# Expert layers of a two-block transformer kernel: 64 of 256 tokens taken from gathered rows, the other 192 against stationary weights

## The chip, the core and the metric

The kernel runs on one core of a Trainium2 chip. A core has TensorE (PE; its weight loads are shown as PEld), VectorE (DVE), ScalarE (ACT), GpSimd (POOL) and SyncE (SP), which run their own instruction streams and meet at semaphores. Sixteen DMA engines move data between DRAM and the on-chip memory. The metric is the device time of one execution in microseconds.

## The reference

Two transformer blocks over 256 tokens of width 2048. Each ends in an expert layer ("PEER") with 16,384 experts of one row each in an up matrix `u_emb` and a down matrix `v_emb`. Eight heads pick 16 experts each, so a token has 128 picks:

```
expert = top-16 of 256 pair sums, per head        # 8 heads x 16 picks per token
g      = softmax(top_s)
a      = gelu(u_emb[expert] . x)                  # one dot product per pick
out    = sum over picks of (g * a) * v_emb[expert]
```

All values are float32. Around the two expert layers stand attention, projections, an mLSTM and an S5 layer, which the change leaves alone.

## The kernel before, in words

The expert layer is computed densely: every token against all 16,384 experts, with the gates of experts that a token did not pick at zero. A float32 matrix is split into a rounded part (`w_hi`) and a rest (`w_lo`), the activations too (`act_hl`), and each product is three matmuls in a reduced float32 format (`fp32r`): high by high, low by high, high by low. An expert stage is 128 tiles of 1 MB. For a tile SP loads two halves of 512 KB into `raw` (four slots, so two tiles), ACT casts them to `w_hi` (L2128), DVE subtracts to get `w_lo` (L2452), PE multiplies. `w_hi` and `w_lo` hold one tile, in four quarters that are handed back by the semaphore `quarter_used`.

- Stages `u1`, `u2` (the up stages): the activations of 128 tokens are the stationary operand, 512 experts stream through (L464 to L466). A tile is 4 quarters x 2 token blocks x 3 = 24 matmuls of 512 columns. In the last half of the stage 64 groups of gate matmuls (`hot`, L455, four of 256 columns each) build the dense gate table `gate_e` out of one-hot matrices that DVE makes (L804 to L808). The activations go to DRAM (`acts_mid`) and return turned.
- Stages `v1`, `v2` (the down stages): the weighted activations (`gate_e` times activation, POOL, L2394) are stationary, 512 of the 2048 output columns stream (L523 to L525). One eighth of the output (512 columns of one token block) is left out of the dense work and is made from gathered rows instead: 32 `quad` steps per stage (L533). A tile is 21 matmuls of 512 columns. At the end PE turns the result by transposes (L546).

The routing (`choose`, DVE) runs between the tiles of the up stage. The S5 tables are made by DVE and ACT between the tiles of `v1`. The order of the work on each engine is written out in the code; `Fori` loops run over groups of tiles.

Of the kernel before, what the change touches and what calls it, by code (L numbers as in the profile page):

```python
# [24 lines left out]
EXP_TILE, SLOTS_TILE = 52, 56  # L25
HOT_DVE, HOT_PE, HOT_ACT, GROUPS = 57, 58, 60, 64
UP_GROUPS = 32
PICKED = 512
QUADS, QUAD_SLOTS = 32, 3
# [21 lines left out]
def tile_bases():  # L51

    base, evac, b, e = {}, {}, 0, 0
    for name, n in STAGES:
        base[name], evac[name] = b, e
        b += n
        e += {"v": 0, "u": n // 2, "g": n // 2, "b": 0}.get(name[0], n)
    return base, evac


def pick_tile(k):

    return 3 + k * 7 // 15


def quad_tile(q):

    return pick_tile(8 * q + 11) + 2


PICKS = [("rows", 0, j) for j in range(4)]
for quad_before in range(QUADS):
    PICKS += [("rows", quad_before + 1, j) for j in range(4)] if quad_before + 1 < QUADS else []
    PICKS += [("acts", quad_before, j) for j in range(4)]
PICKS_AFTER = [[pick for k, pick in enumerate(PICKS) if pick_tile(k) == i] for i in range(128)]
QUADS_AFTER = [[q for q in range(QUADS) if quad_tile(q) == i] for i in range(128)]
# [35 lines left out]
def build_two_blocks(nc, a):  # L112
# [3 lines left out]
    with ExitStack() as ctx:  # L116
# [22 lines left out]
        slots = sb("slots", [P, 3, T])  # L139
        scratch = sb("scratch", [P, 8, T])  # L140
# [3 lines left out]
        acts_mid = nc.dram_tensor("acts_mid", [UP_GROUPS, QT, 4, P, P], F32, kind="Internal").ap()  # L144
# [4 lines left out]
        def flat(lo, hi):  # L149
# [4 lines left out]
        (c_n1, c_mlstm, c_n2, c_fin2, c_bias, c_half_pi, c_pair, c_eight, c_d) = (  # L154
            cols[:, lo:hi] for lo, hi in ((57, 73), (73, 81), (81, 97), (97, 113), (113, 114), (114, 115), (115, 117), (117, 125), (125, 133)))
# [4 lines left out]
        acts_at = nc.sbuf_base  # L160
        up_acts = sb("up_acts", [P, QT, 512])
        slot_at = nc.sbuf_base
        slot_hot = sb("slot_hot", [P, 8, P], F32R)
        gate_at = nc.sbuf_base
        gate_hot = sb("gate_hot", [P, 8, 2, P], F32R)
        last_acts = nc.alloc_sbuf_tensor_at("sb_last_acts", [P, QT, 512], F32, offset=slot_at).ap()
        acts_blocks = [scratch[:, 4:8, :].rearrange("p a b -> p (a b)"), up_acts.rearrange("p t c -> p (t c)")]
# [245 lines left out]
        def experts(pe, blk, split_of, gemm):  # L413
# [76 lines left out]
            for j in range(4):  # L490
                up_tile(1, j)
# [2407 lines left out]
```

## Time and profile before

| | us |
|---|---|
| median of 3 runs (4019.29 to 4020.09) | 4019.5 |
| span of the profiled execution, first to last instruction | 4015.3 |
| PE busy in the span | 3961.1 (99%) |
| DVE busy | 3285.0 (82%) |
| ACT busy | 2211.8 (55%) |
| POOL busy | 1104.6 (28%) |
| DMA traffic | 899.44 MB, 224 GB/s on average |

The profiled execution has no time of its own beside its span; the median of the runs stands 4.2 us above the span. Matmuls are pipelined: a row gives the time from its start to its modelled end, so the distance between the starts of two matmuls is what one costs. The granted clock is 0.999 over the span, which is the 2.4 GHz level.

### The profile page before, as it was taken

The page shows a single profiled execution, that of the slowest core. Times are in us where ns is not written, and L with a number is a line of the kernel's source. Part 1 is how long each engine was busy: PE and PEld are TensorE (multiplying, and loading weights), DVE is VectorE, ACT ScalarE, POOL GpSimd, SP SyncE. Part 2 cuts the span into 40 slices and gives each one's busy share as a digit, 9 for nine tenths or more (in the row PEclk, how much of TensorE's full clock was granted, in tenths as well). Part 3 has the DMA queues.
Part 4 walks back from the last instruction along what each step waited for, and adds up shares of the span by engine and source line. Part 5 has one row for each costly group of instructions (what it writes and reads, how often), then busy time and mean ns, then how long its engine had stood idle before and what let it go on. Part 6 is the DMA issues. An engine that isn't in the chain of part 4 may idle for free.

```text
span 4015.3 us, 67806 instructions
## 1 busy us (share of the span) xinstructions
PE 3961.1 (99%) x21108; PEld 3330.9 (83%) x21108; DVE 3285.0 (82%) x5720; ACT 2211.8 (55%) x3915; POOL 1104.6 (28%) x1021
## 2 busy tenths in 40 slices
PE   8999999999999999999999999999999999999998
PEld 8978899888888877777789899988888887777776
DVE  6467677986999877999879987688699997777786
ACT  5445544555666655555564465455556665555555
POOL 4100010000122256666630002000012225666663
PEclk9999999999999999999999999999999999999999
DMA  6534665677666688898875544666766668888885
GB/s 224 178 113 142 200 177 192 211 219 214 202 200 198 199 299 288 284 330 309 307 242 183 180 157 153 200 199 213 219 200 199 199 201 280 292 288 304 287 288 189
DMA packets 319525, 899.44 MB, mean 224 GB/s; under 512 B 38256, under 2 KB 105584, under 8 KB 316016
## 3 DMA queue, kind: packets, MB, share of 16 engines
q1 hardware_dynamic: 285728, 812.75, 62.0%
q0 software_dynamic: 28672, 67.27, 5.2%
q10 hardware_dynamic: 4944, 17.06, 1.2%
q8 instruction: 107, 1.75, 0.2%
q14 instruction: 74, 0.61, 0.0%
HBM read 846.61 MB, written 50.33 MB: 223 GB/s over the span
## 4 chain that ended last, share of the span: by engine, by line
PE 89%; DVE 7%; ACT 1%; DMA 1%; issue 1%; DVEq 0%; ACTq 0%; SPq 0%
PE psum L464 12%; PE psum L466 11%; PE psum L465 11%; PE psum L523 9%; PE psum L525 9%; PE psum L524 9%; PE psum L1847 5%; PE psum L1848 5%; PE psum L1849 5%; DVE sb_w_lo L2452 3%; PE psum L2039 2%; PE psum L2041 2%; PE psum L2040 2%; PE psum L455 2%; PE psum L533 1%; DMA sb_raw<-in_v 1%
## 5 line engine op out<-in xcount | busy, mean ns | idle before, releaser
L2128 ACT CAST sb_w_hi<-sb_raw 128x512 fp32r<-128x512 f32 x2736 | 1692.9, 622 | 1531.8 <-PE psum L525 502.9
L2452 DVE TENSOR_TENSOR sb_w_lo<-sb_raw,sb_w_hi 128x512 fp32r<-128x512 f32 x2736 | 1918.5, 734 | 658.1 <-ACT sb_w_hi L2128 650.1
L464 PE MATMUL psum<-sb_w_hi,sb_act_hl 128*128 128x512 f32 x2048 | 800.0, 391 | 0.3
L466 PE MATMUL psum<-sb_w_lo,sb_act_hl 128*128 128x512 f32 x2048 | 799.1, 390 | 0.0
L465 PE MATMUL psum<-sb_w_hi,sb_act_hl 128*128 128x512 f32 x2048 | 798.3, 390 | 0.0
L523 PE MATMUL psum<-sb_w_hi,sb_act_hl 128*128 128x512 f32 x1792 | 708.1, 395 | 9.6 <-DVE sb_w_lo L2452 9.0
L525 PE MATMUL psum<-sb_w_hi,sb_act_hl 128*128 128x512 f32 x1792 | 698.5, 390 | 0.0
L524 PE MATMUL psum<-sb_w_lo,sb_act_hl 128*128 128x512 f32 x1792 | 698.2, 390 | 0.0
L2385 POOL TENSOR_TENSOR sb_work<-sb_scratch,sb_work 128x512 f32 x128 | 173.8, 1358 | 1389.0 <-ACT sb_scratch L597 1389.0
L1847 PE MATMUL psum<-sb_act_hl,sb_w_hi 128*128 128x256 f32 x1488 | 429.0, 288 | 26.9 <-DVE sb_w_lo L2452 13.8
L523 PEld LDWEIGHTS psum<-sb_w_hi,sb_act_hl 128*128 128x128 f32 x1792 | 336.3, 188 | 141.2 <-issue 73.8
L464 PEld LDWEIGHTS psum<-sb_w_hi,sb_act_hl 128*128 128x128 f32 x2048 | 384.6, 188 | 81.4 <-DVE sb_w_lo L2452 6.1
L466 PEld LDWEIGHTS psum<-sb_w_lo,sb_act_hl 128*128 128x128 f32 x2048 | 384.6, 188 | 80.3
L465 PEld LDWEIGHTS psum<-sb_w_hi,sb_act_hl 128*128 128x128 f32 x2048 | 384.8, 188 | 74.2
L1848 PE MATMUL psum<-sb_act_hl,sb_w_hi 128*128 128x256 f32 x1488 | 423.1, 284 | 0.0
L1849 PE MATMUL psum<-sb_act_hl,sb_w_lo 128*128 128x256 f32 x1488 | 423.0, 284 | 0.0
L525 PEld LDWEIGHTS psum<-sb_w_hi,sb_act_hl 128*128 128x128 f32 x1792 | 336.5, 188 | 71.3
L524 PEld LDWEIGHTS psum<-sb_w_lo,sb_act_hl 128*128 128x128 f32 x1792 | 336.7, 188 | 66.8
L2407 POOL DMA_INDIRECT sb_picked<-in_picked_v,sb_slots x256 | 284.1, 1110 | 318.1 <-PE psum L533 271.6
L1847 PEld LDWEIGHTS psum<-sb_act_hl,sb_w_hi 128*128 128x128 f32 x1488 | 287.4, 193 | 32.8 <-issue 16.7
L2414 POOL DMA_INDIRECT sb_picked_acts<-acts_mid,sb_slots x256 | 293.4, 1146 | 59.4 <-issue 53.2
L1848 PEld LDWEIGHTS psum<-sb_act_hl,sb_w_hi 128*128 128x128 f32 x1488 | 287.4, 193 | 0.5
(396 smaller groups left out, 4825.4 us busy)
## 6 DMA issues: line engine op xcount, KB each, us to landing
sb_raw<-in_u SPq DMA_DIRECT2D x512, 512.0 KB, 4.1
sb_raw<-in_v SPq DMA_DIRECT2D x512, 512.0 KB, 5.1
sb_raw<-in_w_z SPq DMA_DIRECT2D x82, 512.0 KB, 4.2
sb_raw<-in_w_gates SPq DMA_DIRECT2D x64, 512.0 KB, 3.7
acts_mid<-sb_up_acts SPq DMA_DIRECT2D x124, 256.0 KB, 5.1
sb_raw<-in_w_proj SPq DMA_DIRECT2D x56, 512.0 KB, 4.2
sb_raw<-in_w_q SPq DMA_DIRECT2D x48, 512.0 KB, 3.9
sb_raw<-in_w_branch SPq DMA_DIRECT2D x32, 512.0 KB, 4.0
```

What stands on the lines that cost most here:

```text
L464: pe.matmul(ps, h, w_hi[:, c, :], start=k == 0, stop=False)
L465: pe.matmul(ps, l, w_hi[:, c, :], start=False, stop=False)
L466: return pe.matmul(ps, h, w_lo[:, c, :], start=False, stop=k == 15)
L523: pe.matmul(ps, c_h, w_hi[:, c, :], start=first, stop=False, skip_group_check=True)
L524: pe.matmul(ps, c_h, w_lo[:, c, :], start=False, stop=False, skip_group_check=True)
L525: mm = pe.matmul(ps, c_l, w_hi[:, c, :], start=False, stop=False, skip_group_check=True)
L1847: pe.matmul(ps, w_h, hi[:, k, :], start=start and kk == 0, stop=False)
L1848: pe.matmul(ps, w_h, lo[:, k, :], start=False, stop=False)
L1849: mm = pe.matmul(ps, w_l, hi[:, k, :], start=False, stop=stop and kk == 3)
L2128: act.copy(w_hi[:, c, :], raw[:, 2 * par + c // 2, (c % 2) * 512:(c % 2) * 512 + 512]).then_inc(hi_ready, 1)
L2414: pool.indirect_dma_start(picked_acts[:, at:at + 1], None, acts_flat, bass.IndirectOffsetOnAxis(ap=act_index[:, at:at + 1], axis=0)).then_ ...
L2452: dve.tensor_tensor(w_lo[:, c, :], raw[:, 2 * par + c // 2, (c % 2) * 512:(c % 2) * 512 + 512], w_hi[:, c, :].bitcast(F32), ALU.subtract). ...
```

## The change

The last 64 tokens of the second token block ("own" tokens) leave the dense work of both stages. Their 64 x 128 picks are gathered in 64 steps per matrix: each step fetches 128 rows of 2048 floats (1 MB) by an indirect DMA of POOL, and DVE takes a dot product with the token's row (`dot`) or adds the weighted row to a sum (`add_row`). Four partial sums per token are added up by PE at the end (`add_own`). The other 192 tokens stay dense, now with the weights stationary: a tile of 128 experts is 16 blocks x 3 matmuls of 192 columns, in both stages. `w_hi`/`w_lo` get a second buffer in each stage, and casts and subtractions take 1024 columns at a time. The gates are no longer built by one-hot matmuls. POOL scatters them by indirect DMAs with addition into DRAM tables that were cleared early on (`gates_mid`, 24 MB in all), 256 scatters per block in four independent regions, and SP reads them back, eight DMAs for each four tiles of the down stage. The result of the down stage comes out already turned, so the transposes at its end fall away, as do the `acts_mid` round trip and the quads.

```diff
+OWN, GROUP, PARTS = 64, 32, 4
+OTHERS = T - OWN
+COLUMNS = 32
+OWN_STEPS = OWN * COLUMNS // GROUP
+REGIONS, LANES = 4, 8
+WIDTH = [32, 16]
...
+def dot_tile(k):
+
+    return ROUTE_STEPS + 4 + (2 * k if k < ROUTE_STEPS else 2 * ROUTE_STEPS + (k - ROUTE_STEPS) * 7 // 6)
...
-            def up_products(j, c, t, bank):
-                ps, k = psum[:, bank + t, :], 4 * j + c
-                h, l = (act_hl[:, k, lo + t * P:lo + t * P + P] for lo in (0, T))
-                pe.matmul(ps, h, w_hi[:, c, :], start=k == 0, stop=False)
-                pe.matmul(ps, l, w_hi[:, c, :], start=False, stop=False)
-                return pe.matmul(ps, h, w_lo[:, c, :], start=False, stop=k == 15)
...
+            def up_tile(i, k, wait=True, chunks=()):
+                hi, lo = up_ring[k % 2]
+                if wait:
+                    pe.wait_ge(tile_out, i + (e - 3))
+                ps = psum[:, 4 + k, 0:OTHERS]
+                for c in range(4):
+                    if chunks:
+                        pe.wait_ge(*chunks[c])
+                    if c % 2 == 0:
+                        pe.wait_ge(lo_ready, (i + b) * 4 + (c + 2))
+                    for kk in range(4):
+                        n = 4 * c + kk
+                        pe.matmul(ps, hi[:, c, kk * P:kk * P + P], up_h[:, n, :], start=n == 0, stop=False)
+                        pe.matmul(ps, hi[:, c, kk * P:kk * P + P], up_l[:, n, :], start=False, stop=False)
+                        mm = pe.matmul(ps, lo[:, c, kk * P:kk * P + P], up_h[:, n, :], start=False, stop=n == 15)
+                    mm.then_inc(quarter_used, 1)
+
+            def repeat_rows(g):
+
+                for n in range(4):
+                    if g:
+                        pe.wait_ge(rows_copied, 8 * (blk - 1) + n + 1)
+                    for kk in range(4):
+                        for s in range(PARTS):
+                            mm = pe.matmul(psum[GROUP * s:GROUP * s + GROUP, n, kk * P:kk * P + P],
+                                           own_h[:, 4 * n + kk, GROUP * g:GROUP * g + GROUP], ident, start=True, stop=True)
+                    mm.then_inc(rows_turned_own, 1)
...
+            def add_own():
+
+                pe.wait_ge(sum_done, OWN_STEPS * blk)
+                for g in range(2):
+                    for k in range(KT):
+                        at = (k % 2) * T + OTHERS + GROUP * g
+                        mm = pe.matmul(psum[:, k // 2, at:at + GROUP], own_sums[g][:, k * P:k * P + P], c_same, start=False, stop=False, skip_group_check=True)
+                mm.then_inc(own_spread, 1)
...
+            def dot(k):
+                dve.wait_ge(row_in[k % 3], rows_before(blk, k % 3) + 16 * (k // 3 + 1))
...
+                dve.scalar_tensor_tensor(row, row, 1.0, own_rows[k // COLUMNS], ALU.mult, ALU.mult,
+                                         accum_out=own_dot[:, k:k + 1]).then_inc(dot_done, 1)
...
+                tiles(sp, 0, 128, load_up)
                 load_down(0, 0)
                 load_down(1, 1)
...
+                for r in range(REGIONS):
+                    sp.wait_ge(gate_in[r], 16 * 64 * blk)
+                gates_come(0, 0)
+                sp.wait_ge(quarter_used, 4 * b)
+                gates_come(1, 1)
...
+                def scatter(t, n):
+
+                    turn, r = divmod(n, REGIONS)
+                    pair, lane = divmod(turn, LANES)
+                    at, some = t * P + 32 * pair + LANES * r + lane, slice(0, 4 * WIDTH[t])
+                    before = 64 * blk + 32 * (1 - t) + turn
+                    if before:
+                        pool.wait_ge(gate_in[r], 16 * before)
+                    pool.indirect_dma_start(gates_mid[blk][t][r], bass.IndirectOffsetOnAxis(ap=index_t[some, at:at + 1], axis=0), gate_t[some, at:at + 1], None,
+                                            compute_op=ALU.add).then_inc(gate_in[r], 16)
...
+                pool.wait_ge(gates_cleared, GATES_CLEARED)
+                pool.wait_ge(index_made, 2 * blk + 1)
+                for n in range(128):
+                    scatter(1, n)
+                    if n >= 8 and n % 8 == 0:
+                        fetch_up(fetched)
+                        fetched += 1
```

What this does to PE's stream is seen in an up stage. Before, around the first gate matmuls (`sb_gate_hot`), the experts' columns stream past stationary activations:

```order
L464 MATMUL psum<-sb_w_hi,sb_act_hl 128x512
L465 MATMUL psum<-sb_w_hi,sb_act_hl 128x512
L466 MATMUL psum<-sb_w_lo,sb_act_hl 128x512
L455 MATMUL psum<-sb_gate_hot,sb_slot_hot 128x256 x4
L464 MATMUL psum<-sb_w_hi,sb_act_hl 128x512
L465 MATMUL psum<-sb_w_hi,sb_act_hl 128x512
L466 MATMUL psum<-sb_w_lo,sb_act_hl 128x512
```

In the changed program PE stands at the border of the first two up tiles as follows (`sb_up_both` holds the activations of the 192 tokens, `sb_up_hi` and `sb_up_lo` are the second weight buffer):

```order
L465 MATMUL psum<-sb_up_both,sb_w_hi 128x192
L466 MATMUL psum<-sb_up_both,sb_w_hi 128x192
L467 MATMUL psum<-sb_up_both,sb_w_lo 128x192
L465 MATMUL psum<-sb_up_both,sb_up_hi 128x192
L466 MATMUL psum<-sb_up_both,sb_up_hi 128x192
L467 MATMUL psum<-sb_up_both,sb_up_lo 128x192
```

The operands have changed places (the moving one is named first, the stationary one second), each matmul has 192 columns in place of 512, a tile has 48 of them in place of 24, and no gate matmuls stand between them.

The queue of SP at the passage from the up stage to the down stage was (`acts_mid` is the DRAM copy of the activations, names in brackets are the semaphores waited for):

```order
L1681 DMA sb_scratch<-acts_mid 128x2x512 [waits acts_stored1,acts_stored0,hot_ready]
L1736 DMA sb_raw<-in_v 128x1024 [waits lo_ready] x4
L1681 DMA sb_up_acts<-acts_mid 128x2x512 [waits acts_stored0,acts_stored1]
L1736 DMA sb_raw<-in_v 128x1024 [waits lo_ready] x2
L1672 DMA acts_mid<-sb_last_acts 128x4x128 [waits tile_out] x2
L1736 DMA sb_raw<-in_v 128x1024 [waits lo_ready] x4
```

In the changed program it is, up to the ninth gate load:

```order
L1667 DMA sb_raw<-in_v 128x1024 [waits lo_ready] x4
L1677 DMA sb_scratch<-gates_0_0 128x128 [waits gate_in2,gate_in3,gate_in1,gate_in0]
L1677 DMA sb_scratch<-gates_0_1 128x128
L1677 DMA sb_scratch<-gates_0_2 128x128
L1677 DMA sb_scratch<-gates_0_3 128x128
L1677 DMA sb_scratch<-gates_1_0 128x64
L1677 DMA sb_scratch<-gates_1_1 128x64
L1677 DMA sb_scratch<-gates_1_2 128x64
L1677 DMA sb_scratch<-gates_1_3 128x64
L1677 DMA sb_misc<-gates_0_0 128x128 [waits quarter_used]
```

Behind the loads of the first two down tiles SP now waits for all scatters of the block (`gate_in0` to `gate_in3`), then for the last up tile on PE (`quarter_used`), and the loads of the third down tile stand seven gate loads behind the last row.

POOL's queue in an up stage, where it had only additions to the gate table, now holds scatters, with a row fetch (`in_rows_u`) after each eight:

```order
L2324 DMA gates_1_0<-sb_slots 262656x1 [waits gate_in0]
L2324 DMA gates_1_1<-sb_slots 262656x1 [waits gate_in1]
L2324 DMA gates_1_2<-sb_slots 262656x1 [waits gate_in2]
L2324 DMA gates_1_3<-sb_slots 262656x1 [waits gate_in3]
L2324 DMA gates_1_0<-sb_slots 262656x1 [waits gate_in0]
L2333 DMA sb_work<-in_rows_u,sb_slots 128x2048 [waits quarter_used,own_indexed]
```

Each scatter waits for the one before it in its region, so at most four are under way.

## Rows read from the trace of the kernel before

**Rows 1.** Stages by window: us, busy per engine (instructions), clock, DMA share, GB/s

```profile
691.00:1422.00 731.00, 730.85 (x3337) 607.25 (x3337) 648.50 (x1185) 420.09 (x711) 89.49 (x67) 1.00 0.66 206
1422.00:2084.00 662.00, 654.19 (x2946) 505.39 (x2946) 568.56 (x1001) 380.82 (x682) 415.49 (x382) 1.00 0.86 297
2610.00:3341.00 731.00, 730.85 (x3341) 607.38 (x3340) 648.48 (x1185) 419.88 (x711) 89.10 (x67) 1.00 0.66 206
3341.00:3993.00 652.00, 650.23 (x2946) 506.87 (x2946) 500.71 (x844) 358.50 (x644) 405.49 (x382) 1.00 0.84 284
```

**Rows 2.** The page's costliest groups: expert matmuls, up (L464) and down (L523)

```profile
L464 PE MATMUL psum<-sb_w_hi,sb_act_hl 128*128 128x512 f32 x2048 | 800.0, 391 | 0.3
L523 PE MATMUL psum<-sb_w_hi,sb_act_hl 128*128 128x512 f32 x1792 | 708.1, 395 | 9.6 <-DVE sb_w_lo L2452 9.0
```

**Rows 3.** Timeline of PE: fp32r matmuls of 512 and of 256 columns (start, duration)

```profile
1100.03 0.39 PE L464 MATMUL psum<-sb_w_hi,sb_act_hl 128*128 128x512 f32 x1
...
1100.71 0.39 PE L464 MATMUL psum<-sb_w_hi,sb_act_hl 128*128 128x512 f32 x1
...
29.73 0.28 PE L1847 MATMUL psum<-sb_act_hl,sb_w_hi 128*128 128x256 f32 x1
...
30.45 0.28 PE L1847 MATMUL psum<-sb_act_hl,sb_w_hi 128*128 128x256 f32 x1
```

**Rows 4.** Timeline of PE around a gate group and around a quad

```profile
1104.12 0.64 PE L455 MATMUL psum<-sb_gate_hot,sb_slot_hot 128*128 128x256 f32 x4
1104.59 0.39 PE L464 MATMUL psum<-sb_w_hi,sb_act_hl 128*128 128x512 f32 x1
...
1490.84 0.39 PE L525 MATMUL psum<-sb_w_hi,sb_act_hl 128*128 128x512 f32 x1
1491.16 1.06 PE L533 MATMUL psum<-sb_picked,sb_lone 128*32 128x512 f32 x8
...
1492.49 0.39 PE L524 MATMUL psum<-sb_w_lo,sb_act_hl 128*128 128x512 f32 x1
```

**Rows 5.** Timelines of PEld and PE after a wait; float32 matmuls of 128 columns, durations ns

```profile
16.68 0.19 PEld L1847 LDWEIGHTS psum<-sb_act_hl,sb_w_hi 128*128 128x128 f32 x1
16.79 0.19 PEld L1848 LDWEIGHTS psum<-sb_act_hl,sb_w_hi 128*128 128x128 f32 x1
...
16.73 0.35 PE L1847 MATMUL psum<-sb_act_hl,sb_w_hi 128*128 128x256 f32 x1
16.91 0.28 PE L1848 MATMUL psum<-sb_act_hl,sb_w_hi 128*128 128x256 f32 x1
...
2405.17 2.62 PE L991 MATMUL psum<-sb_work 128*128 128x128 f32 x22
...
L991 PE MATMUL psum<-sb_work x32: 273/275/276, 2405.2 to 2408.6; 128*128 128x128 f32 x32
```

**Rows 6.** DVE groups, shapes apart: count, busy, mean ns of one

```profile
L2452 DVE TENSOR_TENSOR sb_w_lo<-sb_raw,sb_w_hi 128x512 fp32r<-128x512 f32 x2736 | 1918.5, 734 | 658.1 <-ACT sb_w_hi L2128 650.1
L712 DVE TENSOR_TENSOR sb_act_hl<-sb_work,sb_act_hl 128x1024 fp32r<-128x1024 f32 x8 | 9.8, 1226 | 0.3
L776 DVE TENSOR_TENSOR sb_work<-sb_consts,sb_work 128x2048 f32<-128x2048 f32 x8 | 18.3, 2292 | 0.3
```

**Rows 7.** The routing stretch of `u1`: window totals, and the subtractions in it

```profile
691.00:1000.00 309.00, 308.85 (x1359) 253.80 (x1359) 248.99 (x637) 160.11 (x260) 0.00 (x0) 1.00 0.68 209
L2452 DVE TENSOR_TENSOR sb_w_lo<-sb_raw,sb_w_hi 128x512 fp32r<-128x512 f32 x224 | 147.7, 690 | 58.1 <-ACT sb_w_hi L2128 56.8
```

**Rows 8.** POOL's gathers of single floats: durations, and issue to landing

```profile
L2414 POOL DMA_INDIRECT sb_picked_acts<-acts_mid,sb_slots x256: 940/1197/1654, 1443.5 to 3949.8; - x128
...
DMA to landing us min/median/max: 3.2/5.0/7.6
```

**Rows 9.** Timeline of PE at the end of `v1`: transposes, then the next stage

```profile
2083.90 3.66 PE L546 MATMUL psum<-sb_consts,sb_work 128*128 128x128 f32 x32
2089.08 0.36 PE L1847 MATMUL psum<-sb_act_hl,sb_w_hi 128*128 128x256 f32 x1 [1.52 <-issue]
```

More of the change, by code:

```diff
@@ L1 @@
+import itertools
 import math
@@ L391, in eights @@
                 body(i, i % 8)
-        def up_bank(g):
-            return 2 if isinstance(g, int) and g == UP_GROUPS - 1 else 0
         def bank_of(b, first, u):
@@ new lines, in pick_own @@
+            def pick_own():
+                pe.wait_ge(route_done, 2 * blk - 1)
+                for g in range(2):
+                    for s in range(PARTS):
+                        mm = pe.matmul(psum[GROUP * s:GROUP * s + GROUP, g, 0:3 * COLUMNS], ident[:, P - OWN + GROUP * g:P - OWN + GROUP * g + GROUP],
+                                       route_out[:, 1, :, COLUMNS * s:COLUMNS * s + COLUMNS], start=True, stop=True)
+                mm.then_inc(own_spread, 1)
+            for i in range(4):
+                up_tile(i, i, False, split_of({1: 3, 2: 6}[blk]) if i == 0 else ())
+                if 1 <= i < 3:
+                    repeat_rows(i - 1)
@@ L512, in experts, with down_tile @@
+            with pe.Fori(0, 6) as turn:
+                for k in range(4):
+                    up_tile(turn * 4 + (4 + k), k)
+            pick_own()
+            with pe.Fori(0, 25) as turn:
+                for k in range(4):
+                    up_tile(turn * 4 + (28 + k), k)
             b = base[f"v{blk}"]
-            def out_tile(i, par, first):
+            def down_tile(i, k, first=False):
+                hi, lo = down_ring[k]
+                c_h, c_l = coef[k][:, 0:OTHERS], coef[k][:, OTHERS:2 * OTHERS]
@@ L550, in act_experts @@
+            down_tile(1, 1)
+            with pe.Fori(0, 62) as turn:
+                for k in range(2):
+                    down_tile(turn * 2 + (2 + k), k)
+            add_own()
+            down_tile(126, 0)
+            down_tile(127, 1)
         def act_experts(act, blk, root, begin, stage, plain, split):
@@ L671, in square @@
+            first = 0
+            for stop, step in act_s5_steps(act) if blk == 1 else []:
+                for i in range(first, stop):
+                    high(i)
+                step()
+                first = stop
+            for i in range(first, 128):
+                high(i)
+            z0 = base["z2"]
+            if blk == 1:
+                act.wait_ge(quarter_used, 4 * (z0 - 1))
+                split(z0, z0 % 2, False)
             def square(c):
@@ new lines, in dve_experts @@
+            bu, b = base[f"u{blk}"], base[f"v{blk}"]
+            if blk == 1:
+                dve.wait_ge(gates_cleared, GATES_CLEARED)
+            routes = itertools.chain(choose(1), choose(0))
+            for i in range(1, 128):
+                halves(bu + i, up_ring[i % 2])
+                if i <= ROUTE_STEPS or i > ROUTE_STEPS + 3 and i % 2 == 0:
+                    next(routes, None)
+                if i == ROUTE_STEPS + 3:
+                    index_own()
+                for k in DOTS_AFTER[i]:
+                    dot(k)
```

741 lines of the change are left out of this document (302 added, 439 removed).

## Prediction

> **What bounds the kernel now.** I read the table of stages first, because an average over the run says little. The four expert stages take 731 + 662 + 731 + 652 = 2776 us of 4015, and PE is busy for nearly all of each: 730.85 of 731 us in an up stage, 650.23 of 652 in the second down stage [rows 1]. DVE is second with 648 of 731. So a change pays here only by what it takes off PE's stream, and PE's price is the distance between the starts of its matmuls, not their duration. Three matmuls of 512 columns lie 0.68 us apart, 0.2267 us each; six of 256 columns lie 0.72 us apart, 0.120 each [rows 3]. The difference, 0.1067 us for 256 columns, is one column per cycle of 2.4 GHz, with 0.013 us on top of every matmul.
>
> With these the stages add up. Up: 24 x 128 = 3072 matmuls x 0.2267 = 696.4 us [rows 2, 3] (2048 of each of three kinds in two stages). The 64 gate groups occupy 0.47 us each (1104.12 to 1104.59) [rows 4], 30.1 us. That is 726.5 of 731. Down: 2688 x 0.2267 = 609.4; a quad: from 1490.84 to 1492.49 is 1.65 us, in which two ordinary matmuls cost 0.45, so 1.20 each and 38.4 for 32 [rows 4]. That is 648 of 662 and 652: down stages have 14 and 4 us of waits, mostly for `sb_w_lo` [rows 2].
>
> **What a matmul of 192 columns costs.** This is the term on which everything rests, since there are 16 x 3 x 128 = 6144 per stage and 24,576 in all. No matmul of this width is in the trace, so I bound it. By streaming alone it is 192/2.4 = 80 ns and the 13 on top, 0.093 us, and the dense work would shrink by a quarter in columns. But every matmul also has its own weight load of 128 columns. After a wait two weight loads start at 16.68 and 16.79 us, 0.11 apart, and the next matmul begins only when that second load is through (16.91) [rows 5]. A load can't be finished faster than this however idle the array is. The float32 matmuls of 128 columns, which load 128 columns of weights each, run at (2.62 - 0.275)/21 = 0.1117 us (22 in 2.62 us, the last one 0.275 long as the rest) [rows 5]. Below about 230 columns (0.013 + 230/2400 is 0.109) the weight load, not the stream, sets the pace. So my value is 0.110 us, between 0.108 and 0.112, which is the room that these two rows leave; the outer ends are 0.093 if loads and streams overlap in some way that these rows don't show, and 0.120 if the 0.013 us comes on top of the load, which is also the 256-column pace.
>
> The Trainium skill ("TensorE: Matmul & The Clock Gate", section "LDWEIGHTS (loading the stationary operand)") gives P/1.2 ns for P columns, 107 ns here; by that rule the trace agrees, with its 0.11 us. The same page, section "Back-to-back issue gap", gives about 81 ns per matmul for a sustained stream of loads and matmuls of 128 columns. No row here shows that; the rival of streaming alone below is what it would amount to.
>
> **The change, term by term.**
>
> 1. Dense work: removed 2776 us of stages (with their gate groups, quads and waits); added 24,576 x 0.110 = 2703 us. In columns PE streams a quarter less, but it loads twice as many weights: the up stage goes from 731 to 676, the down stage from about 657 to 676.
> 2. PE's own small work for the 64 tokens. `repeat_rows`: 128 float32 matmuls per block, 32 output rows each, four side by side like the quads, two passes each. A quad's 8 passes of 512 columns take 1.2 us with their switches [rows 4]; a quarter of the columns gives 0.3 for 8 passes at most, 256 passes give 9.6. I take 7.5, since the switches come per group and not per four. `add_own`: 32 float32 matmuls, two passes with full weight loads, 64 x 0.1117 = 7.1 [rows 5]. With `pick_own` 15 us a block, 30 in all.
> 3. Passage from up to down. SP's gate load stands behind the last subtraction of the up stage, about 7 us before PE ends (weights are two tiles ahead). Eight issues one after the other (some 3 us, an estimate), a landing of about 5 (nearest row, [rows 8]), POOL's product of about 2 and two splits of coefficients of under 0.5 each (192 columns, against 0.734 for 512 [rows 6]) reach about 4 us past PE's end. I take 5 a block, 10 in all. The third down tile is loaded after PE's end and comes about when PE wants it (two tiles are 10.5 us), so it adds nothing unless it slips.
> 4. Waits like those of today's down stages: 18 us kept.
> 5. Clearing 24 MB of gate tables during the attention part, beside the weight stream: 5 us (0 if it fits between; 24 MB at the 206 GB/s that an up stage moves [rows 1] are 117 us of traffic, against double-loaded weights that tolerate most of it).
> 6. End of a down stage: the 32 transposes go, and a last copy. PE's next stage starts 5.2 us after the transposes' start [rows 9], of which 3 go: -6 in all.
>
> Sum on the profiled execution: 4015.3 - 2776 + 2703 + 30 + 10 + 18 + 5 - 6 = 3999.3, say 4000; with the 4.2 us between its span and the median, **4004 us**, 0.4% faster. Each 0.001 us of the matmul's price is 24.6 us, so 0.108 gives 3955 and 0.112 gives 4053; no change lies at 0.1106.
>
> What hides the rest. DVE, per tile: two subtractions of 1024 columns, 2 x 1.226 = 2.45 us [rows 6] (today four of 0.734); a dot product over 2048 columns like the 2.292 us product [rows 6], every 7/6 tiles at the end of the up stage, 2.0 us; together 4.5 of PE's 5.28. In the routing stretch DVE spends 249.0 - 147.7 = 101 us on routing over 54 tiles [rows 7]; put into 27 tiles for each token half it is about 2.4 a tile with the new index work, 4.85 with the subtractions, and in tiles 31 to 84 half of that plus a dot product every second tile, again 4.85. In `v1` 150 us of row additions, 315 of subtractions, 50 of coefficients and about 60 of S5 tables make 575 of 676. So DVE stays under PE everywhere, but by 8 to 15% only. If that cover goes (a matmul cheaper than 0.10), DVE becomes the bound. ACT, 420 of 731 us today [rows 1], casts the same columns in half as many instructions. DMA: 134 MB of weights and 67 MB of rows per stage in 684 us are 294 GB/s, what the down stages move today at a share of 0.86 [rows 1]; the second weight buffer gives loads a tile more of slack, so I cost it at nothing. POOL: 256 scatters and 64 fetches at 1.2 us [rows 8] are 384 us of an up stage.
>
> **The rivals.**
>
> - *Streaming alone sets the pace* (0.093 us): the two rounded-weight matmuls in a row use the same weights, which might hide one load. Against it: today's L523 and L524 share their stationary operand too and each has its load, and the spacing after a wait [rows 5]. Then PE needs 573 a stage and DVE binds: 84 x 4.85 + 44 x 4.5 = 605 up, 600 and 590 down, 2400 for the four, with the small work of PE hidden in part: about **3670 us**.
> - *The extra 0.013 us comes on top of the weight load* (0.120): 24,576 x 0.010 more, **4250 us**. For it: matmuls of 256 columns already cost that, with a load that takes about as long as the stream. Against it: float32 at 128 columns shows 0.1117.
> - *The scatters end too late* (slower; one mechanism). The first token half's 128 scatters can start at tile 84, 84 x 5.28 = 444 us into a stage of 684, 240 before its end. They are 32 in a row per region, so the point of decision is a landing of 240/32 = 7.5 us each; the nearest row, a gather of single floats, lands in 5.0 us with 7.6 at most [rows 8], and an addition in DRAM has to read and write. At 9 us they take 288, SP stands 48 us at the gates in each block, and PE with it: about **4100 us**.
> - *A narrow matmul loses its rate*, as float32 has it (two cycles a column: 0.1117 for 128 columns [rows 5]): 192 columns would cost 0.162, 24,576 x 0.052 more, **5280 us**. Nothing in the trace is an fp32r matmul under 256 columns, so it can't be excluded.
>
> **How the numbers follow.** Weight load sets the pace, all else hidden: 0.52; its own range by 0.108 to 0.112 and 15 us of waits is 3945 to 4070, of which 0.31 lie faster, 0.09 within 0.2%, 0.12 slower (0.2%, 8 us, is about what a measurement of this kernel can tell from none). Streaming alone: 0.13, faster. On top of the load: 0.09, slower. Late scatters: 0.18, slower. Lost rate: 0.08, slower. This gives faster 0.44, same 0.09, slower 0.47. The predicted time is that of the likeliest case, 4004. The range leaves out streaming alone and lost rate (0.21 together) and holds the others with both on top of each other in part: 3900 to 4290.
>
> **What would show it.** Right: starts of the new matmuls 0.110 us apart in both stages, weight loads as close; up stages of about 690 us and down stages of about 700; DVE busy near 90%; one PE wait of some 5 us at the passage. Wrong: 0.093 or 0.12 between starts; DVE as the releaser of PE through whole stages; a gap on PE before the first down tile with SP waiting for `gate_in`; or two cycles per column.

## The result, and the profile after

The changed kernel takes 4561.2 us (median of 4 runs, 4556.1 to 4562.6) against 4019.4 us before: a ratio of 1.135, with a 95% interval from 1.133 to 1.136. It is 542 us slower, and the prediction (4004, range 3900 to 4290) missed it. Its profiled execution has a span of 4554.3 us.

Start with the four expert stages, windowed as in [rows 1]. The columns are the window, its length, busy time (and instructions) of PE, PEld, DVE, ACT and POOL, granted clock, DMA share and GB/s:

```profile
696.00:1605.00 909.00, 772.41 (x6415) 766.09 (x6414) 560.50 (x831) 309.55 (x400) 545.01 (x320) 0.89 0.72 221
1612.00:2354.00 742.00, 716.29 (x6204) 712.39 (x6205) 569.43 (x608) 324.71 (x425) 187.12 (x126) 0.97 0.84 303
2881.00:3794.00 913.00, 777.35 (x6416) 770.92 (x6414) 559.39 (x831) 309.16 (x399) 547.62 (x320) 0.88 0.72 220
3803.00:4536.00 733.00, 714.50 (x6207) 711.52 (x6207) 529.15 (x450) 300.26 (x385) 208.35 (x126) 0.98 0.82 291
```

The stages sum to 3297 us where they were 2776. The up stages were to be about 690 us and are 909 and 913; the down stages were to be about 700 and are 742 and 733. In the first up stage PE is idle for 137 us and busy for 772, some 77 us more than the same matmuls take at a granted clock of 1.00 (695 us, experiment 1); POOL, 89 us busy before, is 545 us busy.

Is it the matmul, the term on which everything rested? PE's timeline (start, duration, engine, line) at a place where nothing is late:

```profile
1159.94 0.27 PE L465 MATMUL psum<-sb_up_both,sb_w_hi 128*128 128x192 f32 x1
1160.05 0.27 PE L466 MATMUL psum<-sb_up_both,sb_w_hi 128*128 128x192 f32 x1
1160.16 0.28 PE L467 MATMUL psum<-sb_up_both,sb_w_lo 128*128 128x192 f32 x1
```

No: the starts are 0.11 us apart, as forecast. Then what ended PE's waits? Three of the profile page's costliest groups (busy, mean ns, then the idle time before them and its releaser) form a chain:

```profile
L2324 POOL DMA_INDIRECT gates<-sb_slots x512 | 946.9, 1849 | 680.8 <-DVE sb_slots L763 523.1
L465 PE MATMUL psum<-sb_up_both,sb_w_hi 128*128 128x192 f32 x2048 | 618.9, 302 | 207.6 <-DVE sb_w_lo L779 207.6
L787 DVE SCALAR_TENSOR_TENSOR sb_work<-sb_work 128x2048 f32<-128x2048 f32 x86 | 196.8, 2289 | 372.3 <-DMA sb_work<-in_rows_u,sb_slots 372.2
```

Read it from PE backwards. PE waits for a subtraction (L779). The subtraction isn't slow (1225 ns, DVE is only 69% busy): it stands in DVE's program order behind a dot product (L787), and that waits for its fetched row, 372.2 us in all before these 86 dot products and 186.0 before the other 42. The row is late because of POOL. The timeline of one such period, first DVE with the PE matmul that waited, then POOL:

```profile
980.64 2.29 DVE L787 SCALAR_TENSOR_TENSOR sb_work<-sb_work 128x2048 f32<-128x2048 f32 x1 [7.06 <-DMA sb_work<-in_rows_u,sb_slots]
982.86 2.35 DVE L779 TENSOR_TENSOR sb_w_lo<-sb_raw,sb_w_hi 128x1024 fp32r<-128x1024 f32 x2
984.13 0.36 PE L465 MATMUL psum<-sb_up_both,sb_w_hi 128*128 128x192 f32 x1 [3.59 <-DVE sb_w_lo L779]
...
997.77 2.29 DVE L787 SCALAR_TENSOR_TENSOR sb_work<-sb_work 128x2048 f32<-128x2048 f32 x1 [8.55 <-DMA sb_work<-in_rows_u,sb_slots]
```

```profile
974.04 0.99 POOL L2333 DMA_INDIRECT sb_work<-in_rows_u,sb_slots  x1 [0.30 <-issue]
975.33 1.44 POOL L2324 DMA_INDIRECT gates<-sb_slots  x1 [0.30 <-issue]
...
986.80 1.41 POOL L2324 DMA_INDIRECT gates<-sb_slots  x1 [0.30 <-issue]
988.51 1.99 POOL L2324 DMA_INDIRECT gates<-sb_slots  x1 [0.30 <-issue]
990.80 0.99 POOL L2333 DMA_INDIRECT sb_work<-in_rows_u,sb_slots  x1 [0.30 <-issue]
```

POOL waits for nobody here; `issue` 0.30 is the gap between two of its instructions. It issues a row fetch (974.04), eight scatters, and the next fetch (990.80) 16.8 us later. The row lands 6 to 7 us after its issue and DVE starts at once. But DVE's code has a dot in every second tile, and two tiles of 48 matmuls at 0.112 us are 10.7 us. So DVE and PE are dragged down to POOL's pace. PE's idle time lies in the two stretches in which POOL scatters, 68 us in each (848 to 1133 us and 1261 to 1605 us), with 1 us in the 128 us between them. The scatters themselves hardly wait for each other to land: 4.7 us in 6 waits, in all.

### The profile page after: what moved, and what is told of

Its sections match the earlier page's. It is cut to its first block, busy times and chain, and to the rows that moved or that the text cites. A ratio compares the mean times of both kernels' runs of the same rounds, so it can differ in the third digit from the quotient of the medians.

```text
span 4554.3 us, 88341 instructions
## 1 busy us (share of the span) xinstructions
PE 4175.2 (92%) x33736; PEld 4062.6 (89%) x33736; DVE 3135.7 (69%) x4234; ACT 1870.4 (41%) x2771; POOL 1620.9 (36%) x1062
## 4 chain that ended last, share of the span: by engine, by line
PE 28%; POOL 11%; DVE 6%; DMA 5%; issue 4%; ACT 1%; SPq 0%; DVEq 0%; ACTq 0%; POOLq 0%
POOL gates L2324 10%; PE psum L514 5%; PE psum L516 4%; PE psum L515 4%; DMA sb_raw<-in_v 4%; PE psum L1770 2%; PE psum L1772 2%; PE psum L1771 2%; PE psum L465 2%; PE psum L466 2%; PE psum L467 2%; DVE sb_w_lo L2411 1%; DVE sb_w_lo L779 1%; POOL sb_work L2333 1%; DVE sb_own_sums L801 1%
## 5 line engine op out<-in xcount | busy, mean ns | idle before, releaser
L2324 POOL DMA_INDIRECT gates<-sb_slots x512 | 946.9, 1849 | 680.8 <-DVE sb_slots L763 523.1
L465 PE MATMUL psum<-sb_up_both,sb_w_hi 128*128 128x192 f32 x2048 | 618.9, 302 | 207.6 <-DVE sb_w_lo L779 207.6
L779 DVE TENSOR_TENSOR sb_w_lo<-sb_raw,sb_w_hi 128x1024 fp32r<-128x1024 f32 x508 | 612.8, 1225 | 260.6 <-ACT sb_w_hi L568 256.6
L2411 DVE TENSOR_TENSOR sb_w_lo<-sb_raw,sb_w_hi 128x512 fp32r<-128x512 f32 x696 | 475.4, 712 | 294.0 <-ACT sb_w_hi L2051 291.5
L465 PE MATMUL psum<-sb_up_both,sb_up_hi 128*128 128x192 f32 x2048 | 580.4, 283 | 64.7 <-DVE sb_up_lo L779 64.6
L2051 ACT CAST sb_w_hi<-sb_raw 128x512 fp32r<-128x512 f32 x696 | 425.0, 620 | 481.1 <-PE psum L1772 364.8
L466 PE MATMUL psum<-sb_up_both,sb_w_hi 128*128 128x192 f32 x2048 | 612.2, 299 | 0.0
L514 PE MATMUL psum<-sb_coef,sb_w_hi 128*128 128x192 f32 x2048 | 575.0, 281 | 38.5 <-DVE sb_coef L821 38.1
L467 PE MATMUL psum<-sb_up_both,sb_w_lo 128*128 128x192 f32 x2048 | 610.1, 298 | 0.0
L514 PE MATMUL psum<-sb_coef,sb_down_hi 128*128 128x192 f32 x2048 | 567.2, 277 | 21.1 <-DVE sb_coef L821 20.9
L466 PE MATMUL psum<-sb_up_both,sb_up_hi 128*128 128x192 f32 x2048 | 578.1, 282 | 0.0
L467 PE MATMUL psum<-sb_up_both,sb_up_lo 128*128 128x192 f32 x2048 | 577.0, 282 | 0.0
L515 PE MATMUL psum<-sb_coef,sb_w_hi 128*128 128x192 f32 x2048 | 572.5, 280 | 0.0
L515 PE MATMUL psum<-sb_coef,sb_down_hi 128*128 128x192 f32 x2048 | 565.4, 276 | 0.0
L787 DVE SCALAR_TENSOR_TENSOR sb_work<-sb_work 128x2048 f32<-128x2048 f32 x86 | 196.8, 2289 | 372.3 <-DMA sb_work<-in_rows_u,sb_slots 372.2
```

The costliest lines, as they stand in the source:

```text
L465: pe.matmul(ps, hi[:, c, kk * P:kk * P + P], up_h[:, n, :], start=n == 0, stop=False)
L466: pe.matmul(ps, hi[:, c, kk * P:kk * P + P], up_l[:, n, :], start=False, stop=False)
L467: mm = pe.matmul(ps, lo[:, c, kk * P:kk * P + P], up_h[:, n, :], start=False, stop=n == 15)
L514: pe.matmul(ps, hi[:, c, kk * P:kk * P + P], c_h, start=first and kk % 2 == 0, stop=False, skip_group_check=True)
L515: pe.matmul(ps, hi[:, c, kk * P:kk * P + P], c_l, start=False, stop=False, skip_group_check=True)
L779: dve.tensor_tensor(half_of(ring[1], hh), raw[:, 2 * (T0 % 2) + hh, :], half_of(ring[0], hh).bitcast(F32), ALU.subtract).then_inc(lo_ready, 2)
```

## The experiments

All edits are to the changed kernel. Diffs are shortened. Experiments 5, 6 and 7, which have no interval, rest on a single execution each. The letters (A, B and so on) are those of the theories in the texts of what was expected.

**1. No scatters.**

```diff
-   pool.indirect_dma_start(gates_mid[blk][t][r], ..., compute_op=ALU.add)
-   sp.wait_ge(gate_in[r], 16 * 64 * blk)
```

> Leaves out all 512 scatters of gates and the waits for them (every gate of the dense part is then zero); row fetches, dots and everything else stay. Theory A (GpSimd's time per scatter, 1.85 us and 0.30 us behind it, keeps the row fetches back, and VectorE, which runs in program order, waits in its dots): the waits of dots for rows (558 us in all) vanish, an up stage falls from 909 us to about 695 us, and the whole to about 4100 us (4561 minus two times 215, and some us at the two passages). Rival B (the rows themselves land too slowly, because the weight stream takes the DMA engines): the dots wait as before, and the time stays above 4450 us. Rival C (the clock of TensorE falls by itself with 192-column matmuls): waits vanish but the up stage stays at 750 us or more, because the granted clock stays below 0.95. The down stages (742 and 733 us) keep their length under all of them.

Measured: 4123.5 us (ratio 1.026, 1.023 to 1.029). Its stages:

```profile
698.00:1397.00 699.00, 695.67 (x6412) 693.42 (x6411) 565.41 (x834) 309.20 (x399) 93.79 (x64) 1.00 0.80 287
1400.00:2144.00 744.00, 714.43 (x6208) 709.37 (x6208) 570.13 (x608) 325.02 (x427) 191.21 (x126) 0.98 0.85 303
```

The up stage falls to 699 us with PE busy throughout, the clock back at 1.00, although the same rows now come faster (DMA share 0.80 for 0.72). B and C fall, A stands. The rows even take longer to land than with the scatters (a median of 8.4 to 8.9 us from issue, for 7.1), and yet DVE waits only 8 us for them in this stage: what counts is when POOL issues them. The down stage stays as long as it was. 438 of the 542 us go with the scatters.

**2. All scatters and all dots, but no row to wait for.**

```diff
+   if k >= 3: return        # fetch_up: three rows in all
-   dve.wait_ge(row_in[k % 3], ...)
+   dve.wait_ge(dot_done, OWN_STEPS * (blk - 1) + k - 2)   # k >= 3
```

> Fetches only the first three up rows of each block and lets all 64 dots of a block run on these three buffers, so that most dots take wrong rows; all scatters, all dot work on VectorE and all dense work stay. Theory A: with no row to wait for, VectorE keeps pace and an up stage is about 695 us long, but the 256 scatters still take 2.05 to 2.25 us each, so they end later than the up stage does, and the gates for the down stage come late by 50 to 100 us a block: total 4200 to 4300 us. Theory A': scatters last what they last only because fetches stand between them; then total near 4110 us. Rival D (VectorE is overloaded by 4.5 to 4.85 us of work in a tile of 5.3 us, with no part in it for the rows): the up stage stays above 850 us, the total above 4450 us.

Measured: 4289.3 us (1.067, 1.064 to 1.071), with a first up stage of 714 us. So DVE's load was not too high (D falls). But the scatters of the first block, even with nothing but three fetches between them, end at 1470.8 us, 60 us after the last up tile (1410.4), and PE stands:

```profile
1480.36 0.53 PE L514 MATMUL psum<-sb_coef,sb_w_hi 128*128 128x192 f32 x1 [69.97 <-DVE sb_coef L824]
```

That is the prediction's third rival (scatters end too late), hidden in the changed kernel by stalls that made the up stage longer still. Its place was right; the cause is POOL's time, not the landing: in the whole run the scatters wait 0.3 us for one another to land.

**3. Row fetches sooner.** The whole computation.

```diff
-   if n >= 8 and n % 8 == 0:
+   if n % 4 == 3 and fetched < 27:
-   if n % 7 < 2 and fetched < OWN_STEPS:
+   if n % 2 == 0 and fetched < OWN_STEPS:
```

> The whole computation, with another order on GpSimd: a row fetch behind every 4 scatters in the first half (8 before) and behind every 2 in the second (2 of 7 before). Theory A: a fetch comes every 10 us and then every 6 us, as the dots are due, so the stalls in the up stage shrink to under 50 us and an up stage is 720 to 760 us; but GpSimd's sum of work is unchanged, so the scatters end 50 to 110 us behind the last up tile and the down stage starts late; total 4270 to 4380 us. Rival B (rows land too slowly): above 4480 us. If it is under 4150 us, the end of the scatters isn't what comes next.

Measured: 4462.2 us (1.110, 1.106 to 1.115), 99 us faster than the change as made, but 80 above the top of what I expected. The up stage and the gap behind it:

```profile
696.00:1470.00 774.00, 720.37 (x6417) 715.41 (x6417) 563.62 (x834) 309.58 (x400) 534.74 (x269) 0.96 0.78 259
1470.00:1574.00 104.00, 0.40 (x4) 0.23 (x3) 0.12 (x1) 0.51 (x2) 81.11 (x54) 0.52 0.24 7
```

The stage is 14 us above its expected end and the gap near the upper one (110); together they are 878 us a block, and my total had added smaller numbers. The time saved in stalls comes back as a wait for the last scatter: 256 scatters and 64 fetches run almost without a pause (6 us of waits) from 848.1 to 1564.7 us, 2.80 us per scatter with its share of the fetches. From here on another order on POOL has nothing left to fill; only less work on it, or a start before 848 us, could help.

**4. No scatters, and only four down rows a block fetched.**

```diff
+   if k >= 4: return        # fetch_down; all additions stay
```

> On top of the kernel without scatters, fetches only the first four down rows of each block, and lets all additions run on these four buffers. It is about the down stages, which are 742 and 733 us where 690 was predicted. Theory E (64 MB-sized row traffic beside the weight stream: the weights land late, ScalarE waits 278 us for them): a down stage falls by 40 to 50 us to about 695 us, DMA share from 0.91 to about 0.85, and the total lies 80 to 100 us under that of the kernel without scatters. Rival F (VectorE's additions of rows, 2.3 us each, delay the coefficient that TensorE waits for): a down stage falls by less than 15 us, since the additions stay.

Measured: 4053.9 us (1.009, 1.006 to 1.012), 70 below the kernel without scatters. Down stages are 715 and 699 us where they were 744 and 734. DVE does as much as before (572 us busy for 570), DMA share falls from 0.85 to 0.69, and ScalarE's waits for weights (us in total, times, longest) go from 287 us to 36. First without scatters alone, then with the down rows gone too:

```profile
ACT sb_w_hi L568 <- DMA sb_raw<-in_v: 180.4, 91, 7.8
ACT sb_down_hi L568 <- DMA sb_raw<-in_v: 106.8, 51, 4.9
```

```profile
ACT sb_w_hi L568 <- DMA sb_raw<-in_v: 31.4, 17, 5.1
ACT sb_down_hi L568 <- DMA sb_raw<-in_v: 4.5, 5, 2.3
```

So E is right and F falls: 64 row gathers beside a weight stream cost 29 and 35 us a stage (40 to 50 expected). The fetches take POOL's time too (191 us busy in the first down stage, 106 without them), but that isn't what PE waits for: ScalarE is held up by POOL's product of the gates only twice, at the two passages. DVE's work for the S5 tables in `v1` may be behind the 16 us by which the first down stage (715) is longer than the second (699); that wasn't tried.

**5. Fewer columns, without scatters.**

```diff
+   cols = 128 if blk == 1 else 64
-   up_h[:, n, :]            # 192 columns
+   up_h[:, n, 0:cols]
```

> On top of the kernel without scatters: the matmuls of the first block's up stage take 128 token columns and those of the second block's 64, of the 192; the activation repeats the first 64 columns over the 192 (the expert outputs are those of wrong tokens). Theory W (the load of 128x128 weights, 0.112 us, sets the pace of a matmul with 192 columns or fewer): both up stages stay at 0.112 to 0.114 us a matmul, 690 to 700 us long as with 192 columns, total 4110 to 4130 us. Rival X (the columns set it, as 256 columns at 0.120 and 512 at 0.227 would suggest for a straight line): 128 columns about 0.075 us and 64 about 0.05, so that the up stages end near 500 us, where VectorE or the weight stream holds them, and the total lies under 3800 us.

Measured: 4841.7 us, slower by 718 us, which neither theory had. Windows in the up stage of 128 columns (two) and of 64 (one):

```profile
1000.00:1100.00 100.00, 100.00 (x898) 100.00 (x897) 89.61 (x123) 46.30 (x60) 16.83 (x10) 1.00 0.80 290
1400.00:1500.00 100.00, 100.00 (x471) 100.00 (x470) 38.48 (x34) 21.12 (x28) 5.72 (x6) 0.50 0.41 135
3300.00:3400.00 100.00, 100.00 (x470) 100.00 (x471) 48.07 (x78) 22.25 (x29) 4.71 (x5) 0.50 0.47 155
```

Two things show. At full clock 128 columns run 898 matmuls in 100 us, 0.111 us each: the pace of 192, so W is right on the price at that clock and X falls. But PE, busy all the time, is granted 0.50, the lower level of 1.2 GHz, in the stage of 64 columns from 40 us after its start on (0.66 and 0.82 in the 20 us stretches before), and in that of 128 columns from about 1277 us on, after some 580 us at full clock, and after the first idle time of PE in this stage (1.7 us in all between 1230 and 1280). Each matmul then takes 0.213 us, and the stage of 64 columns 1308 us where it was 695. What tips the clock wasn't tried further.

**6. Other forms of scatter.** Block 1 writes, block 2 adds from 16 partitions.

```diff
-   ..., compute_op=ALU.add)
+   ...)                     # block 1
+   some = slice(0, 16)      # block 2, adds
```

> The changed kernel, where the scatters of the first block write instead of adding, and those of the second add only 16 partitions' gates instead of 64 or 128 (most gates of the dense part are then missing). It is read by the duration of one scatter on GpSimd, which is 1.39 us at the least in the changed kernel, for 64 and for 128 partitions alike, and 1.85 in the mean. Theory G (a fixed cost per instruction, most of it neither the add nor the elements): writes take 0.95 to 1.1 us at the least as a row fetch does, because the add is what a fetch lacks; 16 partitions take 1.39 as 128 do. Rival H (time per element): 16 partitions take under 0.8 us at the least, and the second up stage becomes 60 us shorter or more. If writes still take 1.39, the add costs nothing and it is the form of 128 single elements. Total by G: 4561 minus 128 scatters-worth of time in one up stage, near 4480 us.

Measured: 4493.0 us (4480 expected). Durations on POOL (min/median/max ns) of the two forms:

```profile
L2325 POOL DMA_INDIRECT gates<-sb_slots x256: 892/972/3101, 849.1 to 1543.1; - x128
...
L2328 POOL DMA_INDIRECT gates<-sb_slots x256: 1289/1329/3524, 2986.7 to 3716.1; - x128
```

G is right in the main. A write costs 0.89 us at the least, an add 1.39. The expectation had 1.39 us for 64 and for 128 partitions alike; the changed kernel's trace has at the least 1.39 us for 64 and 1.54 for 128, and the 16 of this run take 1.29. So an eighth of the partitions saves a sixth: most of it is a price per instruction, 0.5 us of it for the add.

**7. No dots.**

```diff
-   dve.scalar_tensor_tensor(row, row, 1.0, own_rows[...], accum_out=...)
+   dve.tensor_copy(own_dot[:, k:k + 1], own_gate[:, k:k + 1])
```

> Leaves out the 64 row fetches and the 64 dots of each up stage (a copy of one column stands for each dot, so the own tokens' activations are wrong); all scatters stay. Theory L (a scatter that is issued while VectorE runs an operation with two operands in SBUF, a subtraction of 1.22 us or a dot of 2.29 us, can't start before that operation has ended, and then takes its 1.40 us): without dots only the two subtractions of a tile of 5.4 us are left in the way, 45% of the time with a mean rest of 0.61 us, so a scatter takes 1.65 to 1.70 us in the mean, against 1.92 where all dots run and no rows are waited for. The up stages are 690 to 700 us and the passage to the down stage shrinks from 70 us to between 30 and 45; total 4180 to 4240 us. Rival M (the scatter's length has nothing to do with VectorE and goes with the DMA traffic): the mean stays at 1.85 to 1.92, the passage near 60 us or more.

Measured: 4278.8 us, only 10 below experiment 2; scatters average 1.91 us in the first half of the tokens and 2.11 in the second; passage 81 us. By its numbers this fits M, and my sum for L has failed. But the timeline says why, and it isn't the DMA:

```profile
1303.06 1.23 DVE L779 TENSOR_TENSOR sb_up_lo<-sb_raw,sb_up_hi 128x1024 fp32r<-128x1024 f32 x1 [1.46 <-ACT sb_up_hi L568]
1303.33 2.38 POOL L2323 DMA_INDIRECT gates<-sb_slots  x1 [0.30 <-issue]
1305.74 1.23 DVE L779 TENSOR_TENSOR sb_up_lo<-sb_raw,sb_up_hi 128x1024 fp32r<-128x1024 f32 x1 [1.45 <-ACT sb_up_hi L568]
1306.01 2.38 POOL L2323 DMA_INDIRECT gates<-sb_slots  x1 [0.30 <-issue]
```

Each scatter starts 0.27 us into a subtraction, stands until it ends 0.96 us later, takes its 1.4, and the next one, 0.3 later, falls into the next subtraction. Of the 89 scatters of the first block's second token half that start before PE's last up tile ends, 88 start during a subtraction. The two engines are in step, one scatter per 2.68 us, which is half a tile; I had reckoned with random encounters. I sorted the scatters of the traces by what DVE did at their start. Here 359 of 512 start during a long subtraction: 2.23 us in the mean, and less the rest of that subtraction 1.35 (median). The other 153 take 1.48. In the changed kernel 265 start during a subtraction or a dot (2.20) and 247 don't (1.47, none over 1.62); in experiment 2 it is 215 (2.51) and 297 (1.48). In the changed kernel one can see a scatter behind a dot, which had itself waited for its row:

```profile
1306.24 2.29 DVE L787 SCALAR_TENSOR_TENSOR sb_work<-sb_work 128x2048 f32<-128x2048 f32 x1 [7.18 <-DMA sb_work<-in_rows_u,sb_slots]
1307.13 2.82 POOL L2324 DMA_INDIRECT gates<-sb_slots  x1 [0.30 <-issue]
```

It waits for the dot's end at 1308.53 and takes 1.42 from there. So L's mechanism stands, and its rate of encounters was wrong (70% for 45%). The Trainium skill ("SBUF — State Buffer", section "Who interferes with whom") says that a VectorE instruction with two SBUF inputs contends with a GpSimd instruction that reads SBUF, and the later of the two waits; by that rule the trace agrees for the scatters, with its 2.20 against 1.47 us. The other direction doesn't show: 272 subtractions and 89 dots of the changed kernel start while a scatter is under way, and take 1.22 and 2.29 us as ever. The Trainium skill adds in the same section that `tensor_tensor` was not seen to stall DMAs; for these indirect ones the measurement differs.

**8. Wider matmuls.** The whole computation.

```diff
+   wide = psum[:, 4 + k, 0:T]
-   pe.matmul(ps, hi..., up_h[:, n, :], ...)     # and the one with lo
+   pe.matmul(wide, hi..., up_both[:, n, 0:T], ...)
```

> The changed kernel with the whole computation, but in the up stages two of every three matmuls stream 256 columns instead of 192; the 64 more columns of PSUM are not read. Theory K (TensorE's granted clock falls when too few columns per time pass through it, and a stall of a few us tips a stream of 192-column matmuls over that edge): each matmul is dearer, about 0.117 us for 0.112, but the granted clock in the first half of the scatters (0.83) and the second (0.84) rises to 0.95 or more, so an up stage is 855 to 890 us instead of 909 and the total 4450 to 4520. Rival N (the clock falls because of the stalls alone, whatever the matmuls between them stream): the granted clock there stays at 0.80 to 0.87 and an up stage is 909 us or more, total 4560 to 4620.

Measured: 4578.7 us (1.139, 1.136 to 1.143), 17 slower than the change. Its first scatter phase (the changed kernel: 0.83):

```profile
850.00:1132.00 282.00, 215.69 (x1636) 212.65 (x1634) 143.14 (x276) 79.13 (x102) 235.92 (x140) 0.87 0.63 179
```

The clock rises to 0.87 here and from 0.85 to 0.88 in the second scatter phase, well short of K's 0.95, the stage is 922 us and the total in N's range: K falls, and N fits but for the second phase's clock. The first block's two halves of 128 scatters, with the fetches between them, take 285 and 340 us here, 285 and 338 in the changed kernel; the stage is longer by the time around them, in which POOL isn't the bound. The reading is that PE's speed doesn't matter in these stretches, since POOL's pace sets their length, and that a slow clock mostly fills time in which PE would wait (the 77 us of the first section). That is argued from the traces; no run holds the clock at 1.00 with the stalls in place.

**9. Sooner and wider.** Both edits of 3 and 8.

> The same wider matmuls together with the sooner row fetches (one behind 4 scatters, then behind 2), the whole computation. If GpSimd's own work is what is left (in the kernel with sooner fetches it goes on without a pause from 848 to 1565 us and the down stage starts 10 us behind its end), neither TensorE's clock nor its width matters any more: total within 15 us of that kernel's 4462. If it is below 4430, TensorE still had a part in it.

Measured: 4438.2 us (1.104, 1.094 to 1.114; the two executions lie 33 us apart). That is 24 below experiment 3 and between the two expectations, so PE's part isn't settled. A scatter averaged 1.85 us for 1.92, which at 512 scatters is 36 us and could be the difference, if the scatters fell otherwise against DVE's operations; that is argued, not shown. It is the fastest version here that computes everything, and 10% slower than the kernel before.

**10. The dense part almost alone.** No scatters, up rows or dots, four down rows a block: the edits of 4 (which has that of 1 in it) and 7 together.

> The lower end of the design: the scatters, the fetches of up rows, the dots, and all but four fetches of down rows a block are left out (the own tokens' results and the gates are wrong); the dense part for 192 tokens, the routing and the additions of down rows on VectorE stay. Theory W (24,576 matmuls at the 0.1117 us of a weight load are 2745 us, and with 10 us a stage of PE's small work 2785): the four stages are 2780 to 2800 us, the total 4025 to 4050 us, still slower than before by 0.2 to 0.8%: the width of 192 saves nothing against today's stages of 2776 us. Rival (the rest of the row traffic and the dots still delayed TensorE in the kernel without scatters and down rows): total under 4010 us.

Measured: 4044.4 us (median of 4 runs), 1.0064 (1.0047 to 1.0081).

```profile
694.00:1389.00 695.00, 694.90 (x6419) 693.84 (x6418) 434.62 (x771) 309.88 (x402) 1.98 (x2) 1.00 0.64 192
1389.00:2102.00 713.00, 704.65 (x6208) 703.34 (x6208) 569.32 (x609) 325.88 (x427) 107.08 (x66) 0.99 0.69 228
2628.00:3322.00 694.00, 694.00 (x6416) 693.16 (x6415) 434.58 (x770) 309.41 (x400) 1.98 (x2) 1.00 0.63 193
3323.00:4023.00 700.00, 699.48 (x6205) 699.31 (x6205) 517.62 (x449) 300.13 (x385) 104.16 (x66) 0.99 0.67 215
```

The four stages are 2802 us with PE at 99.7% and nearly nothing to wait for. This is the lower end of the design: 0.6% slower than before although the gates, the row traffic and the dot products of the 64 tokens are left out (only their row additions on DVE stay).

## Why the prediction was wrong

Taking parts away in turn accounts for the 542 us: scatters 438 (4561 to 4123), fetches of down rows 70 (to 4054), up rows and dots 10 (to 4044), and 25 that remain against 4019. The shares hang on the order: the up rows alone, taken away first, were worth 272 (experiment 2), since row fetches and scatters share POOL's time.

**The step that failed** is the last sentence of "What hides the rest": "POOL: 256 scatters and 64 fetches at 1.2 us are 384 us of an up stage". It put POOL under work that is hidden, and failed in three ways.

- *The size.* The 1.2 us came from a gather [rows 8], 0.94 at the least. A scatter with an add is 1.39 at the least; 0.30 us more lies between two instructions, which the idle column of a queue shows and the duration doesn't; and encounters with DVE bring the mean to 1.85. (1.85 + 0.30) x 256 is 550, and 64 fetches of 1.14 with their gaps are 92: 642 for 384.
- *The window.* Even a right sum looks harmless against 684. But no scatter can start before the first index, 152 us into the stage, nor one of the second half before its own. From 848 us there are about 530 us left of the stage as forecast, for 642 us of work. The prediction did name tile 84, and used it for landings alone.
- *The order.* It was never asked at what pace POOL's queue delivers rows and at what pace DVE's code asks for them: 8 scatters and a fetch, 16.8 us, against two tiles, 10.7. DVE's load was summed (4.5 to 4.85 of 5.28 us a tile) as if it could slide; in program order one late row stops the subtraction behind it, and PE.

What the runs showed in its place: POOL has 642 us of work in a stage for which it was given 384, an up stage takes 909 us with it (forecast about 690), and 699 us without the scatters.

**The 192-column matmul** was right in mechanism and nearly in size: 0.112 us in both stages against 0.110 (lower weight-load bound 0.108, upper 0.112). The float32 row at 0.1117 in [rows 5] was the price. The other row there was read loosely: its second weight load starts at 16.79 us and lasts 0.19, so it ends 0.07 us behind the start of the matmul (16.91) that was said to wait for it; only the spacing of 0.11 us holds. Over 24,576 matmuls the 0.002 us are about 45 us, enough by themselves to turn the forecast from 0.4% faster to 0.7% slower; experiment 10 has 0.6%. *Streaming alone* and *on top of the load* fall with it. So does the lost rate, as put: no two cycles a column.

**DMA at nothing** was a mistake in the down stages: 64 fetches of 1 MB at a share of 0.84 made weights late, 64 us in the two stages (experiment 4). That the kernel before reached the same rate ("294 GB/s, what the down stages move today") didn't show that it costs nothing here.

**Right:** clearing the tables (the part ahead of `u1` is 5 us longer), DVE's durations (2.29 and 1.225 us), the cost of PE's small work (an up stage of 694 us is 686 of matmuls and 8 to spare for it).

**The passage** came out near its 5 us in part by luck. PE's waits there are 6.8 and 9.2 us in the changed kernel, but before them SP stands 6.6 and 7.7 us at `gate_in` for the last scatters to land, which the likeliest case had at nothing. So its gate loads begin 1.1 and 0.1 us before PE's end instead of about 7. Without scatters, when they begin 7.8 us before it in the first block, PE waits 2.5 and 1.9 us. First the changed kernel's PE row for the first block and SP's total, then PE's row of experiment 1:

```profile
1612.44 0.53 PE L514 MATMUL psum<-sb_coef,sb_w_hi 128*128 128x192 f32 x1 [6.83 <-DVE sb_coef L821]
...
SPq L1683 <- DMA gates<-sb_slots: 14.3, 4, 6.0
...
1400.22 0.35 PE L514 MATMUL psum<-sb_coef,sb_w_hi 128*128 128x192 f32 x1 [2.53 <-DVE sb_coef L821]
```

## What to carry to other kernels

For every queue write down two numbers beside its busy sum: the earliest time at which its work can begin, and the interval at which it delivers what an in-order engine waits for. When two engines have slack in the sum, one late operand in the program order of one still sets the pace of both. And before tokens are taken out of a dense product, ask what paces the matmul: with weights stationary a quarter fewer columns saved next to nothing here, since [rows 3] gives 0.453 us for a 128 x 512 block and 256 tokens (two times 0.2267), and 192 tokens cost 4 x 0.112 = 0.448.

## What the hardware showed that I had not expected

- PE can be busy all the time and still be granted 0.50 of its clock: at 64 columns a matmul (0.213 us each) for a whole stage but its first 40 us, at 128 columns for its last 220 us (experiment 5, one execution). With 192 columns and no stalls the clock was 1.00; with stalls of PE of 4.5 us in the mean, one every 17 to 19 us, it was 0.83.
- GpSimd's indirect DMA waits out a VectorE operation with two SBUF operands that is under way, then takes its full time: 1.47 us free, 2.20 when it meets one, and periodic code can lock the two in step: 359 of 512 met one in experiment 7, where random encounters would be 45%.
- A scatter that adds costs GpSimd 0.5 us more than one that writes (1.39 against 0.89 at the least, 64 partitions), while 16, 64 or 128 partitions make an add 1.29, 1.39 and 1.54 at the least.
